# The gate projection of a hybrid decoder layer in Strassen quads

### What does this kernel compute?

```python
def _project(h, w_in, b_gate):
    p = h @ w_in
    q, k, v, u, gl = jnp.split(
        p, [ATT_W, ATT_W + KV_W, ATT_W + 2 * KV_W, ATT_W + 2 * KV_W + 2 * D_CONV], axis=-1)
...
    gates = jax.nn.sigmoid(gl + b_gate).reshape(*lead, N_BRANCH, D_MODEL)
    return q, k, v, u, gates

def _finish(x, y_att, y_conv, gates, w_attn_o, w_out, norm2_g, w_up, w_down):
    ya = y_att @ w_attn_o                                          # attention branch -> D_MODEL
    mix = (gates[..., 0, :] * ya + gates[..., 1, :] * y_conv) @ w_out
    h = x + mix
    z = _rmsnorm(h, norm2_g) @ w_up
    return h + jnp.square(jax.nn.relu(z)) @ w_down

# per request group: n = _rmsnorm(x, norm1_g); q, k, v, u, g = _project(n, ...)
# ya: sliding-window attention with sinks; yc: causal depthwise conv, LayerNorm, swish, pointwise
# h = _finish(x, ya, yc, g, ...); outputs: _rmsnorm(h, norm_f_g), new key, value and conv buffers
# x_prompt (2, 8192, 2048), x_sample (128, 4, 2048), D_FF 8192, D_CONV 1024, 16 heads of 64
```

### What was edited?

In every group, the gates of pairs 3 to 7 are made as quads of seven products of eight matmuls, two quads per pair; pairs 0 to 2 stay as they are. The four blocks of a quad are the two output tiles by the two halves of the columns, and the 16 input tiles are split into two halves of 8. `gsum` forms three operand sums per tile pair in new buffers (as side tasks) and two differences in place in `nT` (in hooks of the branches of pair 2). The branches of a pair run after its second quad, on that quad's four banks. Parts of the next quad (M3, M4, M1) run between the products of the current one. The side tasks of the norm follow the 24 operand sums, its last task moves into the branches of the last pair, and eight residual tiles instead of four are loaded at the end. The MLP's own block, seed and weight-sum code moves into shared functions and does the same as before; this part of the diff is left out.

```diff
--- before.py
+++ after.py
@@ -25,7 +25,8 @@
 QN = MT // 2
 SEQW = 36
 M_OUT = [2, 10, 3, 11, 6, 14, 7, 15, 0, 8, 1, 9, 4, 12, 5, 13]
-LATE = [8, 9, 12, 13]
+LATE = [0, 1, 4, 5, 8, 9, 12, 13]
+GS = 3
 T_OUT = [m // 2 + 8 * (m % 2) for m in range(16)]
 NK = 14
 NB = 46
@@ -304,6 +305,11 @@
             wE.append([wE0, over(wsl[i], 0, f"wE1{i}", [128, 8, 128], BF16)])
             c12.append([over(wsl[i], 2048, f"c120{i}", [128, QN], F32), c121])
             ct.append([over(wsl[i], 3456 + j * 1408, f"ct{i}{j}", [128, QN], F32) for j in range(3)] + ct0)
+        ge = [over(H, 0, "ge0", [128, 8, QN], BF16), over(H, 4 * HB, "ge1", [128, 8, QN], BF16),
+              over(LM, 0, "ge2", [128, 8, QN], BF16)]
+        gE1 = over(EX, 0, "gE1", [128, 8, 128], BF16)
+        gc = [over(S2, i * 1408, f"gc{i}", [128, QN], F32) for i in range(2)]
+        gm = [over(PT[0], 8448 + i * 1408, f"gm{i}", [128, QN], F32) for i in range(2)]
         a2x = over(S2, 0, "a2x", [128, 2, MT], BF16)
         a2y = over(LR, 0, "a2y", [128, 3, QN], BF16)
         wf = over(PT[0], 0, "wf", [128, 4096], BF16)
@@ -397,6 +403,42 @@
         def v1(c):
             return vec[:, c:c + 1]
 
+
+        def block(i, w, e, x, ext, name, ks, a=0, z=8):
+            V, X, Y, Z = ps[4 * i:4 * i + 4]
+            b, l, r = {
+                "M3": (V, lambda k: w[:, k, 0:128], lambda k: x(k, 1)),
+                "M4": (V, lambda k: w[:, k + 8, 128:256], lambda k: x(k + 8, 0)),
+                "M1": (V, lambda k: e[:, k, :], lambda k: ext(0, k)),
+                "M5": (X, lambda k: wS[i][:, k, 0:128], lambda k: x(k + 8, 1)),
+                "M7": (V, lambda k: wD[i][:, 1, k, :], lambda k: ext(2, k)),
+                "M2": (Y, lambda k: wS[i][:, k, 128:256], lambda k: x(k, 0)),
+                "M6": (Z, lambda k: wD[i][:, 0, k, :], lambda k: ext(1, k)),
+            }[name]
+            for k in range(a, z):
+                P.op("pe", "matmul", inc=(k == z - 1), out=b[:, 0:QN], lhsT=l(ks[k]), rhs=r(ks[k]),
+                     start=(name == "M3" and k == 0), stop=(k == 7), skip_group_check=True)
+
+        def seed(i, m, name):
+            V, X, Y, Z = ps[4 * i:4 * i + 4]
+            if name == "M3":
+                act(X[:, 0:QN], V[:, 0:QN], AF.Copy)
+                act(m[:, :], V[:, 0:QN], AF.Copy)
+            else:
+                act((Y if name == "M4" else Z)[:, 0:QN], V[:, 0:QN], AF.Copy)
+
+        def wsums(k, i, e, what):
+            w = wsl[slot(k)][:, :]
+            head = list(w.ap[0])
+            at = lambda off, dims: bass.AP(tensor=w.tensor, offset=w.offset + off, ap=[head] + dims)
+            for x in what:
+                if x == "S":
+                    tt(wS[i][:, :, :].rearrange("p k c -> p (k c)"), w[:, 2048:4096], w[:, 0:2048], ALU.add)
+                elif x == "D":
+                    tt(wD[i][:, :, :, :], at(128, [[1920, 2], [256, 8], [1, 128]]),
+                       at(0, [[2176, 2], [256, 8], [1, 128]]), ALU.subtract)
+                else:
+                    tt(e[:, :, :], at(0, [[256, 8], [1, 128]]), at(2176, [[256, 8], [1, 128]]), ALU.add)
 
         side = []
 
@@ -1010,38 +1054,121 @@
                             bias=hbg[:, bias + jj:bias + jj + 1])
                         step()
 
-            def branches(p):
+            def branches(p, banks=None, hooks=()):
                 w = slab()
+                ready = list(hooks)
+                n_ = [0]
                 for j in range(2):
                     jj = 2 * p + j
                     i = jj % 4 if p < 2 else j
                     f = slice(j * 128, j * 128 + 128)
                     for t, src, k0 in ((tA, qo, 0), (tB, cT, 8)):
                         for c0, n in CH:
-                            b = bank()
+                            b = ps[banks[n_[0] % 4]] if banks else bank()
+                            n_[0] += 1
                             mm(b[:, 0:n], [(w[:, k0 + k, f], src[:, k, c0:c0 + n]) for k in range(8)])
                             c = slice(c0, c0 + n)
                             stt(t[:, i, c], t[:, i, c], 1.0, b[:, 0:n], ALU.add, ALU.mult)
                             if k0:
                                 tt(mix[:, jj, c], tB[:, i, c], tA[:, i, c], ALU.add)
+                            if p < 2 or k0 and p >= GS:
+                                step()
+                            if ready:
+                                ready.pop(0)()
+
+            half = lambda k, h: nT[:, k, halo + h * QN:halo + h * QN + QN]
+            gq = [(p, t, bias) for p in range(GS, 8) for t, bias in ((tA, 0), (tB, 16))]
+            gE = [wE0, gE1]
+
+            def gk(q):
+                return NB * g + len(quads) * g + 8 * g + NK + 6 + 3 * (GS - 2) + 3 * (q // 2) + q % 2
+
+            def gsum(k, o):
+                if o == "a":
+                    tt(ge[0][:, k, :], half(k, 0), half(k + 8, 1), ALU.add)
+                elif o == "b":
+                    tt(ge[1][:, k, :], half(k, 0), half(k, 1), ALU.add)
+                elif o == "c":
+                    tt(ge[2][:, k, :], half(k + 8, 0), half(k + 8, 1), ALU.add)
+                elif o == "B":
+                    tt(half(k, 1), half(k, 1), half(k + 8, 1), ALU.subtract)
+                else:
+                    tt(half(k + 8, 0), half(k + 8, 0), half(k, 0), ALU.subtract)
+
+            def gweights(q, what):
+                if q < len(gq):
+                    wsums(gk(q), q % 2, gE[q % 2], what)
+
+            def gblock(q, name):
+                if q >= len(gq):
+                    return
+                w = wsl[slot(gk(q))][:, :].rearrange("p (k c) -> p k c", k=16)
+                block(q % 2, w, gE[q % 2], half, lambda e, k: ge[e][:, k, :], name, range(8))
+                if name in ("M3", "M4", "M1"):
+                    seed(q % 2, gm[q % 2], name)
+
+            def gquad(q):
+                p, t, bias = gq[q]
+                V, X, Y, Z = ps[4 * (q % 2):4 * (q % 2) + 4]
+                assert nxt[0] == gk(q)
+                slab()
+                tanh = lambda o, i, j: act(o, i, AF.Tanh, scale=0.5,
+                                           bias=hbg[:, bias + 2 * p + j:bias + 2 * p + j + 1])
+                n = slice(0, QN)
+                gweights(q + 1, "SE")
+                gblock(q + 1, "M3")
+                gblock(q, "M5")
+                act(gc[q % 2][:, :], X[:, n], AF.Copy)
+                tanh(t[:, 0, hi], X[:, n], 0)
+                step()
+                gblock(q, "M7")
+                tt(t[:, 0, lo], V[:, n], gc[q % 2][:, :], ALU.subtract)
+                gblock(q + 1, "M4")
+                tanh(t[:, 0, lo], t[:, 0, lo], 0)
+                gweights(q + 1, "D")
+                step()
+                gblock(q, "M2")
+                tt(t[:, 1, lo], Y[:, n], gm[q % 2][:, :], ALU.subtract)
+                step()
+                gblock(q, "M6")
+                tt(t[:, 1, hi], Z[:, n], t[:, 1, lo], ALU.subtract)
+                gblock(q + 1, "M1")
+                tanh(t[:, 1, 0:M], t[:, 1, 0:M], 1)
+                step()
 
             for p in range(2):
                 gate(p, tA, 0)
                 gate(p, tB, 16)
             drain()
+            side.extend([lambda k=k, o=o: gsum(k, o) for k in range(8) for o in "abc"])
             if not last:
                 begin, tasks = norm1_squares(g + 1, xrP)
                 begin()
-                side.extend(tasks)
+                side.extend(tasks[:-1])
             side.extend([lambda m=m: load_res([m]) for m in M_OUT if m not in LATE])
             for p in range(2):
                 branches(p)
-            for p in range(2, 8):
+            for p in range(2, GS):
                 gate(p, tA, 0)
                 gate(p, tB, 16)
-                branches(p)
-            drain()
-            load_res(LATE)
+                gweights(0, "SED")
+                pair = lambda *x: [gsum(k, o) for k, o in x]
+                hooks = [lambda i=i: pair(*[(2 * i + k, "B") for k in range(2)]) for i in range(4)]
+                hooks += [lambda i=i: pair(*[(4 * i + k, "C") for k in range(4)]) for i in range(2)]
+                hooks[5] = lambda f=hooks[5]: (f(), gblock(0, "M3"))
+                branches(p, range(4, 8), hooks)
+            gblock(0, "M4")
+            gblock(0, "M1")
+            for q in range(len(gq)):
+                gquad(q)
+                if q % 2:
+                    end = q == len(gq) - 1
+                    if end:
+                        drain()
+                        load_res(LATE[:4])
+                        bi[0] = 0
+                    branches(gq[q][0], (5, 4, 6, 7), [tasks[-1]] if end and not last else ())
+            load_res(LATE[4:])
 
...
```

More of the change, by code:

```diff
@@ L988, in front @@
                 P.dma("sp", uo[:, :, :], ucs[:, :, :], "d_uo")
+        lo, hi = slice(0, QN), slice(QN, 2 * QN)
         def gates(g):
@@ L1070, in gates @@
                 f()
-        lo, hi = slice(0, QN), slice(QN, 2 * QN)
         def tile(fb, t):
@@ L1106, in weights @@
```

(4 more changed lines are left out.)

### What did one profiled run look like?

The page is one execution under the profiler, slowest core; times in us unless marked ns, Lnnn a source line. Parts: engine busy times, 40 slices in busy tenths (PEclk is TensorE's granted clock), DMA queues, the critical chain, the costliest instruction groups (busy, mean ns, idle before and its releaser), DMA issues.

```text
span 3277.5 us, 62725 instructions; the slowest of 8 cores (3264.2 to 3277.5 us)
## 1 busy us (share of the span) xinstructions
PE 3171.4 (97%) x22468; PEld 2058.8 (63%) x22468; DVE 2033.1 (62%) x3045; ACT 1144.7 (35%) x2458; POOL 847.9 (26%) x882
## 2 busy tenths in 40 slices
PE   6999999999999999999899999999899999999998
PEld 4655666666666656666566666665566666666667
DVE  4464335978776645533597877664962259787765
ACT  2233223534434233322353443422331135344342
POOL 0220000353454021000035445302400003534540
PEclk7999999999999999999999999999999999999999
DMA  7666786566667986677967667798557666666783
GB/s 151 103 136 125 161 170 121 107 126 121 124 127 137 184 178 148 135 161 161 160 118 127 122 124 128 140 204 188 118 114 148 114 123 107 126 122 124 126 144 98
DMA packets 83696, 446.92 MB, mean 136 GB/s; under 512 B 11168, under 2 KB 19552, under 8 KB 39648
## 3 DMA queue, kind: packets, MB, share of 16 engines
q0 software_dynamic: 48672, 349.58, 60.7%
q1 hardware_dynamic: 29136, 87.87, 8.8%
q10 hardware_dynamic: 5584, 5.45, 0.5%
HBM read 769.82 MB, written 28.24 MB: 243 GB/s over the span
## 4 chain that ended last, share of the span: by engine, by line
PE 86%; DVE 7%; DMA 3%; issue 2%; ACT 1%; POOL 0%; DVEq 0%; SPq 0%; ACTq 0%; POOLq 0%
PE ps L163 86%; DMA wsl<-wst 1%; DVE wE L163 1%; DVE wD L163 1%; DVE wS L163 1%; DMA ush<-ud 1%; DVE ctEX L163 1%; DVE a2p L163 1%; DVE ct L163 1%; DVE ctS L163 1%; DMA vec<-vecs 0%; DVE a2e L163 0%; DVE rden L163 0%; DMA ud<-um 0%; POOL ct L163 0%
## 5 line engine op out<-in xcount | busy, mean ns | idle before, releaser
L163 PE MATMUL ps<-nT,wsl 128*128 128x352 bf16 (+3 forms) x5632 | 875.5, 315 | 19.2 <-DVE nT L163 11.5
L163 PEld LDWEIGHTS ps<-nT,wsl 128*128 128x128 bf16 x5632 | 550.3, 99 | 338.5 <-issue 53.8
L163 POOL DMA_DIRECT2D wsl<-wst x326 | 182.4, 560 | 1439.7 <-PE ps L163 1226.1
L163 ACT ACTIVATE ps<-ps 128x352 f32<-128x352 f32 x504 | 226.1, 449 | 555.1 <-PE ps L163 350.1
L163 PE MATMUL ps<-a2p,wsl 128*128 128x352 bf16 (+2 forms) x2464 | 374.4, 305 | 0.0
L163 PEld LDWEIGHTS ps<-a2p,wsl 128*128 128x128 bf16 x2464 | 235.9, 98 | 113.8 <-issue 0.8
L163 DVE TENSOR_TENSOR wS<-wsl 128x2048 bf16<-128x2048 bf16 x168 | 263.7, 1569 | 15.5 <-DMA wsl<-wst 15.5
L163 PE MATMUL ps<-hbe,wD 128*128 128x352 bf16 x1536 | 260.5, 312 | 4.1 <-ACT ps L163 4.1
L163 PE MATMUL ps<-hbp,wsl 128*128 128x352 bf16 x1536 | 260.6, 313 | 2.3 <-DVE hbp L163 1.3
L163 PE MATMUL ps<-hbp,wS 128*128 128x352 bf16 x1536 | 260.5, 313 | 0.0
L163 PE MATMUL ps<-mixT,wsl 128*128 128x352 bf16 x1536 | 231.3, 314 | 7.0 <-DMA wsl<-wst 6.2
(11 more groups left out here) (190 smaller groups left out, 4418.1 us busy)
## 6 DMA issues: line engine op xcount, KB each, us to landing
wsl<-wst POOLq DMA_DIRECT2D x326, 1024.0 KB, 9.6
H<-x SPq DMA_DIRECT2D x48, 352.0 KB, 8.7
xrP<-x SPq DMA_DIRECT2D x32, 352.0 KB, 5.2
xrX<-x SPq DMA_DIRECT2D x32, 352.0 KB, 21.7
y<-H SPq DMA_DIRECT2D x8, 1408.0 KB, 15.2
xs<-xp SPq DMA_DIRECT2D x8, 512.0 KB, 7.8
wx<-wst POOLq DMA_DIRECT2D x3, 1024.0 KB, 22.4
ud<-um ACTq DMA_DIRECT2D x64, 46.0 KB, 4.2
```

The lines of the kernel that those rows point to most:

```text
L163: i = getattr(eng, ins[0])(**ins[1])
```

### How long did it take before?

| | |
|---|---|
| median of the runs | 3276.46 us (lowest 3275.22) |
| the profiled execution | 3279.14 us; span 3277.5 us, cores 3264.2 to 3277.5 us |
| granted TensorE clock, mean per core | 0.987 to 0.990 |
| busy: TensorE, VectorE, ScalarE, GpSimd | 97%, 62%, 35%, 26% |
| TensorE matmuls | 22,468 |
| chain that ended last | PE 86%, DVE 7%, DMA 3%, issue 2%, ACT 1% |
| HBM read over the span | 769.82 MB |

### Faster or slower?

The kernel needs nearly the same time, 0.42% less.

| | before | after |
|---|---|---|
| median of the runs | 3276.67 us | 3262.72 us |
| ratio, 95% interval | | 0.9958 [0.9945, 0.9971] |
| the profiled execution | 3279.14 us; cores 3264.2 to 3277.5 us | 3266.47 us; cores 3248.2 to 3264.9 us |
| median of the eight core spans | 3271.1 us | 3255.4 us |
| TensorE matmuls | 22,468 | 22,228 |

The change gained 14.0 us where 28 us was forecast.

The account below looks back on a forecast made before the run. The prediction took TensorE to set the time (busy 97% of the span, 86% of the chain of waits). It summed 3276 - 36 (matmuls removed) + 8 (added costs) = 3248 us, range 3239 to 3264 us.

Parts of the forecast that it names:

- 240 matmuls of 0.150 us leave, 36 us.: Gate stage: 64 matmuls of a slab become 56, in 10 slabs of each of 3 groups, taking 36 us off the path.
- The seam into the first quad: Start of the quads: 16 differences of 0.53 us on VectorE delay the first quad 2 to 4 us per group, 6 to 12 in all.
- VectorE carries its added work beside TensorE: Gate quads: weight sums, evictions and branch work take VectorE some 18 us of a pair's 27 us, mostly hidden beside TensorE.
- 1 us per group set aside: Gate stage: allowance for slabs beside residual and norm loads, DMA share reaching 0.87, and four residual tiles coming late.
- The strongest rival: Gate pairs: slabs wanted earlier and closer together land late, each of 15 pairs waits 4 us, time 3300 us; no separate chance.
- 3276 - 36 + 8: Whole kernel: time before, less 36 us for removed matmuls, plus 8 us of added costs, giving 3248 us.

### Why was the prediction wrong?

The main cause: in groups 0 and 1 the side work for the next group's norm, squares on ScalarE and additions on VectorE, waits for its input loads in the queues in which the quads' seeds and the branch evictions stand. That cost 14.6 us of the 36 us that the removed matmuls are worth: the gate stage, from the first branch matmul to the output projection, took 192.7 and 187.7 us (mean of eight cores; 192.1 before), and 182.9 us in both groups once nothing waited for those loads, with the loads themselves kept. That the 3262.72 us lie within the stated 3239 to 3264 us is no merit of the sum: what took the gain was priced at 3 us in it, or not at all.

- *240 matmuls of 0.150 us leave, 36 us.* Right. Group 2, which has no such side work, went from 190.9 to 179.9 us, 11.0 of its 12.0; with the side steps of a quad halved and the next norm's rstd put back behind the branches, the other groups gained 11.0 us each as well.
- *The seam into the first quad, where VectorE forms 16 differences in place, costs 2 to 4 us per group.* Too much: 0.75 us of waiting, and 1.0 us in all per group. The differences were done in time; what was waited for is a seed copy on ScalarE.
- *VectorE carries its added work beside TensorE, some 18 us in the 27 us of a pair.* Right, for the sums: a pair takes 26.25 us without holes, VectorE was busy 15.2 us of it in group 2 and, with the side work, 18.1 us in group 0 of the kernel without the holes, and with the same work and no waiting for loads the stage had only the seam and the hole of the reciprocals (below).
- *1 us per group set aside for waits on residual and norm loads and on late slabs.* This is the step that failed, in size and in place. Measured, waits on the norm loads cost 9.8 us in group 0 and 4.8 us in group 1. A busy DMA was seen, but a late load was priced as a late slab; no slab was late in the gate stage of any core. Two things made the squares wait. The change gave a quad four side steps and a pair twelve, in 26.25 us, where a pair had eight in 28.6 us; a load is asked for five steps ahead of its square, which leaves it some 11 us in place of 18 (estimates from these spacings). And the loads landed in a median of 10.0 us where it had been 5.2; the traces put this down to the weight slabs, now asked for three at a time: over the eight cores a load took 16.0 us on average with three slabs on their way, 5.1 us with one. With the steps of a quad halved, the loads took as long (10.5 us), but ScalarE waited 24.9 us for them in place of 54.5, where no seed or eviction stood close behind, and the stage dropped to 182.9 us. No run spread the slabs.
- *Not in the sum at all:* the last task of the next norm (its reciprocal root, the rstd), moved into the branches of the last pair. Its two reciprocals, 4.56 us on VectorE, hold up evictions: 1.8 us per group, 3.6 us in all.
- *The strongest rival, slabs wanted closer together and late by 4 us in each of the 15 pairs.* Half of it happened: from 50 us into the stages of groups 0 and 1 slabs landed in a median of 15.9 us where it had been 9.6, but TensorE never waited for one in the gates. The norm loads between them paid.
- *3276 - 36 + 8.* The terms of the prediction, 6 to 12 us for the seams and 3 us for the DMA, make 9 to 15 us and not 8, so by its own terms the forecast was 3249 to 3255 us.

The sum as measured: 36 - 14.6 - 3.6 - 3 x 1.0 = 14.8 us, which is what the three gate stages gained (575.1 to 560.3 us), and the time gained 14.0 us. The kernels without the waits got less from their better gate stages than these say: with the loads going where nobody waits the ratio to the kernel before was 0.9919, with the side steps halved 0.9926, against 0.9958 of the change, that is 13 and 10 us of 3277 where 14.6 were to be had. The rest went behind the gates of group 1, where residual rows, slabs and three output copies of 5.6 MB meet: without the copies that part took 632 to 634 us in the changed kernel and in the one with the halved steps and the rstd put back, with them 643.7 us in the changed kernel and 646 to 648 us in the three whose norm loads no longer stopped TensorE. The traces show where these three differ: on the SyncE queue the copies stand behind the residual loads, and they started 12.4 us after the start of the output projection in the changed kernel (mean of the cores), 19.8 us where nobody waits for the loads, and 36.6 to 39.8 us with the steps halved, which puts the residual loads later. Slabs asked for while they ran took up to 45 us to land, and the start of the MLP stood for them. With nobody waiting for the loads the four cores whose copies started at 12.0 to 17.7 us took 643.5 to 645.6 us for that part, the four with 24.0 to 25.2 us 646.6 to 648.4 us. No run moved the copies alone.

### What carries over to other kernels?

When a stage takes on new work of ScalarE or VectorE that TensorE waits for, look at everything else in those queues, and ask of each instruction what it waits for: a side task that waited was harmless in the kernel before (114.9 us of VectorE's waiting, no hole on TensorE), and stops TensorE once a seed or an eviction that it needs stands close behind. Side tasks that are paced by steps come as fast as the steps do, while their loads do not: when the steps come closer, some have to go, as in the run with half of them, or the ring behind them has to be deeper, which was not tried. Look also at when the other streams ask: the same slabs, three at a time in place of one every 9.55 us, went with twice the landing time of the loads between them. A stage without the side work (here group 2) shows in the same trace what the change itself is worth.

### What did the runs show of the hardware?

A hole of 2.37 us on TensorE cost more than its length: the granted clock was 0.58 over the next 4.1 us, most of it at the lower level of 1.2 GHz, and sixteen matmuls took 4.22 us where they take 2.55. Not every hole did this: after the one of 2.11 us (core 1, group 0) and one of 3.40 us (core 3, group 0) the clock stayed at 1.00. The windows of the changed kernel around it (length, busy time and count of each engine, granted clock, DMA share, GB/s):

```profile
402.00:404.30 2.30, 0.00 (x0) 0.01 (x1) 1.45 (x3) 2.02 (x4) 0.00 (x0) 1.00 0.83 305
404.30:408.40 4.10, 4.08 (x17) 2.18 (x18) 3.45 (x7) 1.46 (x2) 0.00 (x0) 0.58 0.32 91
408.40:412.00 3.60, 3.60 (x26) 2.37 (x25) 2.42 (x5) 0.00 (x0) 0.52 (x1) 1.00 0.35 105
```

How long a 352 KB load takes went by how many weight slabs of 1 MB were on their way when it was asked for. Over the eight cores of the changed kernel, in groups 0 and 1 from 50 us into the gate stage on, it was 3.6 us on average with none (34 loads), 5.1 with one (39), 11.8 with two (87) and 16.0 with three (48); in the kernel before 4.1 with none (30) and 5.5 with one (114), and there were never more.

The same weight sum on VectorE took 1.22 us in the gate stage, where GpSimd does no arithmetic, and 1.64 us in the MLP, where it does; the first line is from the gate stage of group 1 in the changed kernel, the second from its MLP. Sum by sum, on the slowest core, the 114 during which GpSimd did no arithmetic took 1.21 us on average and 1.23 at most, and the 84 in which it did 1.92 us. That GpSimd's work is the reason is what these suggest; no run took it away.

```profile
L164 DVE TENSOR_TENSOR wS<-wsl 128x2048 bf16<-128x2048 bf16 x9 | 11.0, 1218 | 0.0
```

```profile
L164 DVE TENSOR_TENSOR wS<-wsl 128x2048 bf16<-128x2048 bf16 x35 | 57.2, 1636 | 0.0
```
